# A two-block transformer kernel: the second expert product with activations loaded and weights streamed, and a last norm by rows

## The edit

In the second expert product `g_hi` and `g_lo` become the loaded operand (128 experts by 128 tokens) and half a weight tile (512 columns) the streamed one, so that the sum has tokens on the partitions and four banks hold two token tiles by two halves of the channels. For the residual by rows, `xT` is transposed to `x_rows` by 16 transposes after tiles 8 to 11, and the gain is spread over the partitions by products of ones with eight diagonal matrices (`gain_row`) after tiles 16 and 17; ScalarE copies both out of the banks. The last norm's weights come as a 128x1024 array by one more load of 512 KB. In the last tile the first token tile's sums come first. Residual, squares (with a sum along the free direction), scaling and store then go by halves of rows. The semaphores' declarations, the packing of `final` and the reordering on the host are left out below.

```diff
@@ -124,6 +124,9 @@
     cols = sb("cols", [N_COLS])
     const = sb("const", [N_CONST])
     xT = sb("xT", [DC, T])
+    with ExitStack() as last:
+        x_rows = sb("x_rows", [TT, D], last)
+        gain_row, final_row = sb("gain_row", [D], last), sb("final_row", [D], last)
     h_hi, h_lo = sb("h_hi", [DC, T], dt=F32R), sb("h_lo", [DC, T], dt=F32R)
     w_hi, w_lo = sb("w_hi", [2, TILE], dt=F32R), sb("w_lo", [2, TILE], dt=F32R)
     rstd = sb("rstd", [T])
...
@@ -233,7 +236,11 @@
     yT = cv[:, 0:DC, :]
     group_root = {"head": rows["lf"][0:GROUPS, 0, :], "group": rows["row_a"][0:GROUPS, 0, :]}
     pq = acts[:, 80:80 + 2 * PEER_HEADS, :]
-    outT = acts[:, 0:DC, :]
+    y_rows = acts[:, 0:DC, :].rearrange("p n t -> p (n t)").rearrange("p (a b) -> p a b", a=TT)
+    out_rows = acts[:, DC:2 * DC, :].rearrange("p n t -> p (n t)").rearrange("p (a b) -> p a b", a=TT)
+    squares = acts[:, 2 * DC:3 * DC, :].rearrange("p n t -> p (n t)").rearrange("p (a b) -> p a b", a=TT)
+    diagonals = acts[:, 0:4, :].rearrange("p n t -> p (n t)").rearrange("p (c d) -> p c d", c=DC)
+    final_sums, final_root = acts[:, 3 * DC, 0:2 * TT], acts[:, 3 * DC, 8:8 + TT]
 
     def acts_view(at, a, b):
         return acts[:, at:at + DC, :].rearrange("p n t -> p (n t)").rearrange("p (a b) -> p a b", a=a)
...
@@ -352,13 +360,16 @@
 
         for j in range(N_ALL):
             fetch(j)
+            if j == FIRST_V + 6:
+                nc.sync.dma_start(final_row[:, :], final_d).then_inc(cols_loaded, 16)
             n = j - STREAM["mlp_in"]
             if 0 <= n < 2 * DC * RING:
                 ada_load(n)
-        for n in range(DC // 2):
-            nc.sync.wait_ge(out_ready, 2 * n + 2)
-            nc.sync.dma_start(out_d[:, 2 * n:2 * n + 2, :], outT[:, 2 * n:2 * n + 2, :]).then_inc(stored, 16)
-        nc.sync.wait_ge(stored, 16 * DC // 2)
+        for i in range(2 * TT):
+            t, n = i // 2, i % 2
+            nc.sync.wait_ge(out_ready, i + 1)
+            nc.sync.dma_start(out_d[:, t:t + 1, half(n)], out_rows[:, t:t + 1, half(n)]).then_inc(stored, 16)
+        nc.sync.wait_ge(stored, 16 * 2 * TT)
 
     def tensor_program():
         mm = nc.tensor.matmul
...
@@ -755,20 +766,37 @@
                 gates_of(group_after(n))
 
         nc.tensor.wait_ge(hot_gated, 2 * N_GROUPS)
+        def turn_rows(t, n):
+            for k in range(4):
+                step = nc.tensor.transpose(banks[2 * t + n][:, chunk(k)], xT[:, 4 * n + k, chunk(t)], ident)
+            step.then_inc(rows_turned, 1)
+
+        def spread_gain(n):
+            nc.tensor.wait_ge(mod_ready, 2)
+            nc.tensor.wait_ge(rows_copied, n + 1)
+            for k in range(4):
+                step = mm(banks[n][:, chunk(k)], ones, diagonals[:, 4 * n + k, :], start=True, stop=True)
+            step.then_inc(rows_turned, 1)
+
         for n in range(NKEYS):
             j = FIRST_V + n
             nc.tensor.wait_ge(g_rest, n + 1)
-            for part in range(2):
-                nc.tensor.wait_ge(*rest_at(j, part))
-                for c in range(part * DC // 2, (part + 1) * DC // 2):
-                    step = add_parts(banks[4 + c // 2][:, (c % 2) * T:(c % 2 + 1) * T], tile_parts(j, c),
-                                     (g_hi[:, n % 2, :], g_lo[:, n % 2, :]), n == 0 and c % 2 == 0,
-                                     n == NKEYS - 1 and c % 2 == 1, skip=True)
-                step.then_inc(tile_used, 1)
-        nc.tensor.wait_ge(u_gelu, NKEYS)
-        for c in range(DC):
-            nc.tensor.wait_ge(final_squared, c + 1)
-            mm(banks[0][:, 0:T], ones, acts[:, 2 * DC + c % RING, :], start=c == 0, stop=c == DC - 1).then_inc(final_used, 1)
+            if n == NKEYS - 1:
+                nc.tensor.wait_ge(*rest_at(j, 1))
+                order = [(t, part) for t in range(TT) for part in range(2)]
+            else:
+                order = [(t, part) for part in range(2) for t in range(TT)]
+            for t, part in order:
+                if t == 0:
+                    nc.tensor.wait_ge(*rest_at(j, part))
+                step = add_parts(banks[4 + 2 * t + part][:, :], (g_hi[:, n % 2, chunk(t)], g_lo[:, n % 2, chunk(t)]),
+                                 (w_hi[:, j % 2, half(part)], w_lo[:, j % 2, half(part)]), n == 0, n == NKEYS - 1)
+                if part == 1 if n == NKEYS - 1 else t == 1:
+                    step.then_inc(tile_used, 1)
+            if 8 <= n < 12:
+                turn_rows((n - 8) // 2, n % 2)
+            if 16 <= n < 18:
+                spread_gain(n - 16)
 
     def scalar_program():
         act = nc.scalar.activation
...
@@ -1065,13 +1093,22 @@
             nc.scalar.wait_ge(tile_used, used_at(FIRST_V + n - 2))
             nc.scalar.copy(g_hi[:, n % 2, :], acts[:, n, :]).then_inc(g_rounded, 1)
             round_tile(FIRST_V + n)
-        for c in range(DC):
-            nc.scalar.wait_ge(x_final, c + 1)
-            if c >= RING:
-                nc.scalar.wait_ge(final_used, c - RING + 1)
-            act(acts[:, 2 * DC + c % RING, :], xT[:, c, :], ACT.Square).then_inc(final_squared, 1)
-        nc.scalar.wait_ge(final_used, DC)
-        root(0)
+            if 9 <= n < 13:
+                i = n - 9
+                nc.scalar.wait_ge(rows_turned, i + 1)
+                nc.scalar.copy(x_rows[:, i // 2, half(i % 2)], banks[i][:, :]).then_inc(rows_copied, 1)
+            if 18 <= n < 20:
+                i = n - 18
+                nc.scalar.wait_ge(rows_turned, 5 + i)
+                nc.scalar.copy(gain_row[:, half(i)], banks[i][:, :]).then_inc(rows_copied, 1)
+        for t in range(TT):
+            for n in range(2):
+                i = 2 * t + n
+                nc.scalar.wait_ge(x_final, i + 1)
+                act(squares[:, t, half(n)], y_rows[:, t, half(n)], ACT.Square,
+                    accum_out=final_sums[:, i:i + 1]).then_inc(final_squared, 1)
+            nc.scalar.wait_ge(final_summed, t + 1)
+            act(final_root[:, t:t + 1], final_sums[:, 2 * t:2 * t + 1], ACT.Sqrt, bias=eps_col, scale=1.0 / D).then_inc(norm_root, 1)
 
     def vector_program():
         tt, ts, stt = nc.vector.tensor_tensor, nc.vector.tensor_scalar, nc.vector.scalar_tensor_tensor
...
@@ -1542,14 +1579,29 @@
             nc.vector.wait_ge(g_rounded, n + 1)
             tt(g_lo[:, n % 2, :], acts[:, n, :], g_hi[:, n % 2, :], ALU.subtract).then_inc(g_rest, 1)
             rest_tile(FIRST_V + n)
-        nc.vector.wait_ge(tile_used, used_at(N_ALL - 1))
-        for c in range(DC):
-            stt(xT[:, c, :], banks[4 + c // 2][:, (c % 2) * T:(c % 2 + 1) * T], modulation(5, c), xT[:, c, :], ALU.mult,
-                ALU.add).then_inc(x_final, 1)
-        reciprocal_root(7)
-        nc.vector.wait_ge(rstd_ready, 7)
-        for c in range(DC):
-            stt(outT[:, c, :], xT[:, c, :], col("final", c), rstd[:, :], ALU.mult, ALU.mult).then_inc(out_ready, 1)
+            if n == 12:
+                for c in range(DC):
+                    step = ts(diagonals[:, c, :], ident, modulation(5, c), None, ALU.mult)
+                step.then_inc(mod_ready, 1)
+        nc.vector.wait_ge(rows_copied, 6)
+        for t in range(TT):
+            nc.vector.wait_ge(tile_used, used_at(N_ALL - 1, t))
+            for n in range(2):
+                tt(y_rows[:, t, half(n)], banks[4 + 2 * t + n][:, :], gain_row[:, half(n)], ALU.mult).then_inc(vector_chain, 1)
+                nc.vector.wait_ge(vector_chain, chain())
+                tt(y_rows[:, t, half(n)], y_rows[:, t, half(n)], x_rows[:, t, half(n)], ALU.add).then_inc(x_final, 1)
+        nc.vector.wait_ge(cols_loaded, 32)
+        for t in range(TT):
+            nc.vector.wait_ge(final_squared, 2 * t + 2)
+            tt(final_sums[:, 2 * t:2 * t + 1], final_sums[:, 2 * t:2 * t + 1], final_sums[:, 2 * t + 1:2 * t + 2],
+               ALU.add).then_inc(final_summed, 1)
+        for t in range(TT):
+            nc.vector.wait_ge(norm_root, 7 + t)
+            nc.vector.reciprocal(final_root[:, t:t + 1], final_root[:, t:t + 1]).then_inc(vector_chain, 1)
+            nc.vector.wait_ge(vector_chain, chain())
+            for n in range(2):
+                stt(out_rows[:, t, half(n)], y_rows[:, t, half(n)], final_root[:, t:t + 1], final_row[:, half(n)], ALU.mult,
+                    ALU.mult).then_inc(out_ready, 1)
 
     def gpsimd_program():
         tt = nc.gpsimd.tensor_tensor
...
```

More of the change, by code:

```diff
@@ L61 @@
                   ("tap0", 20), ("tap1", 20), ("tap2", 20), ("conv_b", 20), ("mlstm_norm", HC),
-                  ("hyena_norm", HC), ("norm1", DC), ("pool_scale", HC), ("norm2", DC), ("final", DC),
+                  ("hyena_norm", HC), ("norm1", DC), ("pool_scale", HC), ("norm2", DC),
                   ("b_ada", N_MOD * DC), ("c", DC), ("b_gates", 1), ("filt_b", 3), ("filt_freq", 3)):
@@ L111, in build @@
 def build(nc, x_d, tiles_d, u_d, v_d, ada_d, cols_d, const_d, const1_d, att_d, gate_w_d, f1_d, f23_d, f4_d,
-          fbias_d, poolw_d, keys_d, out_d):
```

(13 more changed lines are left out.)

## What the kernel has to compute

```python
# peer_ffn: 8 heads pick 16 experts each out of 16384
act = jax.nn.gelu(jnp.einsum('cd,chkd->chk', xc, u), approximate=False)
y = jnp.einsum('chk,chkd->cd', (gate * act), vv)          # vv = expert_v[eid]
...
x = x + g2 * peer_ffn(h2, peer_wq[l], peer_subkeys[l], peer_u[l], peer_v[l])
return rmsnorm(x, final_g)                                # x * rsqrt(mean(x*x) + 1e-6) * final_g
```

## The kernel as it stood

| what | value |
|---|---|
| time, median of 3 runs | 1563.84 us (1563.04 to 1565.21) |
| the profiled execution: its own time, its span | 1563.13 us, 1561.8 us |
| TensorE busy over the span | 1410.3 us (90%) |
| VectorE, ScalarE busy | 1069.1 us (68%), 811.0 us (52%) |
| end of the chain: the last matmul of the expert product | ends at 1549.1 us, 12.7 us before the end |
| in it: residual, ones products, reciprocal, 8 scalings | first residual 0.49 us; 3.71 us; 1.76 us; 3.26 us |
| store `out<-acts`, 256 KB, issue to landing | 2.2 us (median of 4) |
| activation rest `g_lo` (L1543), 128x256 | 426 ns each |
| activation rounding `g_hi` (L1066), 128x256 | 407 ns each |
| weight rounding `w_hi` (L787), 128x512, from 1280 us on | 617 ns each |

### Profiler output for the unedited kernel

The page is one execution under the profiler, slowest core; times in us unless marked ns, Lnnn a source line. Parts: engine busy times, 40 slices in busy tenths (PEclk is TensorE's granted clock), DMA queues, the critical chain, the costliest instruction groups (busy, mean ns, idle before and its releaser), DMA issues.

```text
span 1561.8 us, 26883 instructions
## 1 busy us (share of the span) xinstructions
PE 1410.3 (90%) x10540; PEld 1319.9 (85%) x10540; DVE 1069.1 (68%) x2010; ACT 811.0 (52%) x1769; POOL 293.7 (19%) x260
## 2 busy tenths in 40 slices
PE   5969877789899987889994999999999999999997
PEld 5934434688799976889994999999999999999997
DVE  6844664589967545655999777788865655656565
ACT  4641222534444245445442888888865454545543
POOL 1000000367600200104993322222200000000000
PEclk9987977899999889989997999999999999999999
DMA  7520000288878443344552444444455655556553
GB/s 257 180 77 1 27 27 8 66 290 273 267 263 303 150 151 126 108 130 152 178 179 83 135 148 143 152 145 146 148 163 177 187 180 186 180 185 182 183 186 113
DMA packets 68171, 243.38 MB, mean 156 GB/s; under 512 B 7658, under 2 KB 7978, under 8 KB 67596
## 3 DMA queue, kind: packets, MB, share of 16 engines
q1 hardware_dynamic: 66960, 234.91, 47.6%
q10 hardware_dynamic: 780, 4.25, 0.7%
q0 software_dynamic: 304, 2.49, 0.4%
HBM read 240.57 MB, written 1.05 MB: 155 GB/s over the span
## 4 chain that ended last, share of the span: by engine, by line
PE 74%; DVE 18%; ACT 4%; issue 1%; DMA 1%; POOL 0%; ACTq 0%; SPq 0%; DVEq 0%
PE bank L367 21%; PE bank L369 20%; PE bank L368 20%; PE bank L732 4%; DVE w_lo L1083 3%; ACT w_hi L787 2%; DVE bank L1473 1%; PE bank L611 1%; PE bank L487 1%; DVE acts L1421 1%; PE bank L459 1%; DVE acts L1451 1%; DVE rstd L1088 1%; DVE parts L1225 1%; DVE bank L1477 1%
## 5 line engine op out<-in xcount | busy, mean ns | idle before, releaser
L1083 DVE TENSOR_TENSOR w_lo<-ring,w_hi 128x512 fp32r<-128x512 f32 x716 | 524.5, 770 | 193.9 <-ACT w_hi L787 178.9
L367 PE MATMUL bank<-h_hi,w_hi 128*128 128x256 f32 x1824 | 533.9, 293 | 56.3 <-POOL w_lo L1617 21.1
L368 PE MATMUL bank<-h_lo,w_hi 128*128 128x256 f32 x1824 | 522.5, 286 | 0.0
L369 PE MATMUL bank<-h_hi,w_lo 128*128 128x256 f32 x1824 | 522.0, 286 | 0.0
L787 ACT CAST w_hi<-ring 128x512 fp32r<-128x512 f32 x792 | 453.7, 617 | 75.5 <-PE bank L369 65.3
L367 PEld LDWEIGHTS bank<-h_hi,w_hi 128*128 128x128 f32 x1824 | 356.3, 195 | 71.1 <-issue 36.0
L368 PEld LDWEIGHTS bank<-h_lo,w_hi 128*128 128x128 f32 x1824 | 356.9, 196 | 0.1
L369 PEld LDWEIGHTS bank<-h_hi,w_lo 128*128 128x128 f32 x1824 | 356.3, 195 | 0.0
L367 PE MATMUL bank<-g_hi,w_hi 128*128 128x256 f32 x1024 | 289.9, 283 | 0.5 <-DVE w_lo L1083 0.4
L368 PE MATMUL bank<-g_lo,w_hi 128*128 128x256 f32 x1024 | 289.8, 283 | 0.0
L369 PE MATMUL bank<-g_hi,w_lo 128*128 128x256 f32 x1024 | 289.8, 283 | 0.0
(11 more groups left out here) (267 smaller groups left out, 1613.5 us busy)
## 6 DMA issues: line engine op xcount, KB each, us to landing
ring<-in_tiles SPq DMA_DIRECT2D x140, 512.0 KB, 3.9
ring<-in_experts_u SPq DMA_DIRECT2D x128, 512.0 KB, 3.6
ring<-in_experts_v SPq DMA_DIRECT2D x128, 512.0 KB, 4.3
ada_w<-in_w_ada SPq DMA_DIRECT2D x64, 384.0 KB, 4.2
const<-in_const ACTq DMA_DIRECT2D x1, 2976.0 KB
att<-in_att POOLq DMA_DIRECT2D x1, 2048.0 KB, 8.0
xT<-in_x SPq DMA_DIRECT2D x1, 1024.0 KB, 6.0
out<-acts SPq DMA_DIRECT2D x4, 256.0 KB, 2.2
```

The costliest lines, as they stand in the source:

```text
L367: mm(out, weight[0], moving[0], start=start, stop=False, skip_group_check=skip)
L368: mm(out, weight[0], moving[1], start=False, stop=False, skip_group_check=skip)
L369: return mm(out, weight[1], moving[0], start=False, stop=stop, skip_group_check=skip)
L1083: tt(w_lo[:, j % 2, half(n)], ring[:, j % RING, half(n)], w_hi[:, j % 2, half(n)], ALU.subtract).then_inc(rest_by_vector, 1)
```

## Forecast, written ahead of the run

TensorE was taken to set the pace of the second expert product. Wider matmuls, preparation, work beside it and tail summed as -19.5 + 5.3 + 0.5 - 0.5 = -14 to -16 us, giving 1549 us, range 1543.5 to 1554.

## On the chip

The kernel now needs 1.0% less time.

The kernel after takes 1547.52 us (median of 6 runs, 1540.90 to 1549.96) against 1563.44 us before (median of 6, 1560.47 to 1565.21): a ratio of 0.9895 with the 95% interval 0.9872 to 0.9917, or 15.9 us less. A second series gave 1544.90 us against 1564.12 us (ratio 0.9882, 0.9864 to 0.9899). The profiled execution took 1549.96 us with a span of 1548.7 us, so it is one of the longer ones.

A forecast was written before the change was run, and what follows sets the result against it.

The forecast's parts named there:

- Main cause: Second expert product, paced by TensorE: 12 matmuls of 512 columns per tile instead of 24 of 256 save 18 to 20 us.
- The suppliers keep up: Second expert product: two weight rests of 0.69 us and one activation rest of 0.43 us per tile stay below 2.73 us.
- The preparation: Inside the second product's stream: 16 transposes and 8 spreading products add 5.3 us on TensorE.
- the price of the transposes: TensorE inside the stream: 16 transposes of 128x128 cost 3.4 us, by the 16 of the first block.
- The spreading products: TensorE inside the stream: 8 products of 128 columns take about 1.9 us, from eight last sums' 3.7 us.
- The copies and diagonals: On ScalarE and VectorE beside the stream: at most a microsecond, entered in the sum as 0.5.
- The tail: After the second product: 12.7 us hardly shrinks, to 12.2, a gain of 0.5; row operations begin 1.3 us earlier.
- the scalings: In the tail: four scalings, about 0.75 us each by twice the 0.41 of half the width.
- The wait that the forecast named: In the tail: ScalarE's second squares wait for the first token tile's sum, formed by VectorE after all eight row operations.
- The slower case: Second product: interruptions lower the clock, 2.4 us more per tile; ten such tiles give 1573 us; slower by over 0.2%: 0.04.

## Afterwards

### Why the prediction was right, and which terms were off

The forecast was 1549 us in a range of 1543.5 to 1554; measured were 1547.5 us, and 1544.9 us in a second series.

**Main cause: right.** The second expert product is paced by TensorE alone, and half as many matmuls of twice the columns do the same work in less time: 0.120 us for 256 columns and 0.227 us for 512. The forecast took this from an earlier stage that already ran in the wide form and put it at 18 to 20 us for 128 tiles. With the wide pieces cut back to 256 columns and all else of the change kept, the stretch from the product's first matmul to its last (the stream) grew from 352.5 to 372.7 us and the kernel took 1565.2 us, as before the change. So the width is worth 20.2 us. Exchanging the operands saves nothing by itself; it lets the streamed side be wider, since the weights offer 512 columns and the tokens only 256.

**What lies behind the 0.120 us.** At the granted clock of 1.00, 256 more columns cost 107 ns more (0.227 against 0.120 us), 0.42 ns each. By that, with 128 columns loaded, pieces of 256 and 512 cost 107 and 213 ns for their columns and 13 to 14 ns besides. With 64 loaded, pieces of 256 took 0.113 us. So the extra, which the change pays half as often, goes with the columns loaded. Pieces of 128 with 128 loaded took 0.111 us, hardly less than pieces of 256: there the load of 128 columns is the pace. With 64 loaded they took 0.060 us. At 256 columns the kernel before stood just above that floor. The runs with 64 loaded also write half the partitions, which no run separates from the load. The Trainium skill, TensorE: Matmul & The Clock Gate, section "LDWEIGHTS (loading the stationary operand)", gives columns / 1.2 ns for a load, by which 128 columns take 107 ns, an estimate. The 0.111 us are near it. The same page, section "Back-to-back issue gap", gives 216 ns for 512 columns in isolation and about 131 ns sustained with loads. Here it was 227 ns, and the measurement decides.

**The suppliers keep up: right.** With the shorter tile VectorE and ScalarE were busy 63 and 53 us in 100, and TensorE had no pause in them. In the whole stream it waited once, 0.5 us ahead of the second tile, where it had waited 0.4 us before the change.

**The preparation: over-priced.** The 16 transposes that turn the residual to rows, and the 8 products that spread the gain, were put at 5.3 us, with 0.5 us for what runs beside them. Leaving them out, and discounting a 1.25 us stall that the run's own substitute made, showed 3.6 us. The term that was mis-sized is the price of the transposes, 3.4 us from 16 transposes in the first block. Those ran mostly at the lower clock level:

```profile
132.00:135.00 3.00, 3.00 (x15) 2.59 (x15) 0.69 (x1) 1.18 (x3) 1.00 (x2) 0.51 0.01 1
```

```profile
1209.00:1220.00 11.00, 11.00 (x58) 9.13 (x57) 6.12 (x15) 6.14 (x13) 0.00 (x0) 1.00 0.49 169
```

The first window is of the kernel before, over the rows that gave the price: granted clock 0.51. The second is of the kernel after, over the new transposes: 1.00. The first block's 16 started 0.21 us apart, the new ones 0.11. There four of them set back the next tile by about 0.48 us, 1.9 us in all. The spreading products were put at 1.9 us and set the tiles back by 1.8. The copies and diagonals, put at half a microsecond, cost TensorE nothing that the trace shows.

**The tail: right in kind, half in size.** It was said to shrink by 0.5 us and shrank by 1.0, from 13.0 to 12.0 us after the last matmul's start. The early first token tile gives 1.4 us (with the last tile's old order the tail was 13.4 us). The forecast had the scalings at 0.75 us each by twice 0.41, which is 0.82; they took 0.75. The wait that the forecast named, ScalarE's second squares behind a sum that VectorE forms too late, costs 1.8 us ahead of the first scaling; with that sum moved forward the tail was 10.9 us.

**The slower case: absent.** The forecast's way to be slower was that the interruptions let the clock fall. The granted clock stayed at 1.00 from 1200 to 1280 us, in which all transposes and spreading products lie.

The traces' sum is -20.2 + 3.6 - 1.0 = -17.6 us. Two errors of the forecast, 2 us too much for the preparation and 1 us too little elsewhere, made it a little cautious. That the first series' -15.9 us lies nearer to the forecast's -14.8 (1549 against the 1563.84 us of before) than the stage's own -17.6 does is luck. The two series gave -15.9 and -19.2 us, on either side of the traces' sum, and the traces place such differences in the unchanged first 1180 us: the second product's first matmul started anywhere from 1176.65 to 1184.12 us in twelve profiles with the same code ahead of it, while stream and tail repeated to 0.02 us in a second profile of the kernel after. The kernel after was 0.7 us behind the kernel before at 494 us, 4.6 us at 596 us and 4.5 us at the product's start. From 520 to 600 us its granted clock was 0.81, where the kernel before had 0.85. Why the clock differs from run to run stays open.

### What to carry to other kernels

Where TensorE is without a pause at the full clock and each matmul brings its own load, load the operand with the fewer free columns and stream the one that can fill a bank: here 512 columns instead of 256 took 20.2 us, or 5.4%, off the stage. With 128 columns loaded, the load set the pace of pieces of 192 columns and fewer, so narrow pieces saved nothing there. Take a price only from rows at the granted clock of the place where it will be paid. When a change is worth one or two microseconds and whole runs differ by nine, read the stage's own length from the trace, which repeated to 0.02 us here.

### What the hardware showed beyond expectation

Narrowing the streamed side below 256 columns made the stream almost twice as long (689.4 us at 128 columns against 372.7 us at 256), since matmuls of 128 columns with 128 columns loaded kept to 0.111 us. With 64 columns loaded they took 0.060 us, and the extra of the matmuls of 256 columns halved (6 to 7 ns instead of 13). How far a load of 64 columns alone would go isn't shown, since the 0.060 us are what 128 streamed columns (53 ns by the 0.42 ns each) and that extra add up to. And the runs of one kernel differ by up to 9 us (1540.90 to 1549.96 us). In the two profiles compared, most of the difference arose around one earlier, sparser stage, with a lower granted clock there (0.81 against 0.85).
